# A fused chain of six mixer layers on one core: other order of the first transfers, ki/wi with stationary weights, index scores inside a unit, transposes a unit later

## The chip, the cores and the metric

One core of a Trainium2 chip runs the whole program in one launch. Its engines are PE (TensorE), DVE (VectorE), ACT (ScalarE), POOL (GpSimd) and SP (SyncE, which here only issues transfers); each takes its own instructions in order, and they wait for each other by semaphores. The metric is the device time of the launch in microseconds, lower is better; several runs are given by their median.

## What is computed

256 tokens of width 1024, in float32, go through six layers; each adds its mixer's output to x, which is normalized first.

```python
def first_block(x, ...):                    # four layers: A, B, C, A
    for i in range(DEPTH):
        # A: short_conv_mixer, B: dsa_mixer, C: mla_mixer
        x = x + mixer(rmsnorm(x, norm), ...)
# then second_block: pooling_mixer, stick_breaking_mixer, rms_norm

def short_conv_mixer(xn, w_in, conv_w, conv_b, w_out):          # A
    bg, cg, hv, z = jnp.split(xn @ w_in, 4, axis=-1)
    u = cg * hv
    y = conv3(u) + conv_b                   # causal, depthwise, width 3
    return (bg * y * jax.nn.silu(z)) @ w_out

def dsa_mixer(xn, positions, w_in, q_norm, k_norm, w_out):      # B
    q, k, v, z, qi, ki, wi = jnp.split(xn @ w_in, cuts, axis=-1)
    q, k = rope(rmsnorm(q)), rope(rmsnorm(k))      # 16 heads of 64
    qi, ki = rope on the first 32 of 64            # 8 index heads, one ki
    rel = relu(einsum("qhd,sd->qhs", qi, ki)); score = einsum("qh,qhs->qs", wi, rel)
    # keys outside the visible chunks are masked, the 64 best scores per query are kept,
    # softmax attention over those keys
    return (o * jax.nn.silu(z)) @ w_out
```

## The kernel before

Weights are read once, in *units* of up to 2 MB. Unit u lands in `raw[u % 2]`, ACT writes its rounded high part `whi` (L409), DVE the remainder `wlo` (L779), each in two halves; PE adds three products per tile (high x high, high x low, low x high; `three`, L1503). `landed`, `hi_ready`, `lo_ready` and `unit_done` count these steps. x stands in `xT` (128 x 8 x 256) with the parts `xh` and `xl` made by `renorm` on ACT and DVE. Units are numbered by `A0, B0, C0, A1, P0, S0 = 0, 10, 22, 36, 46, 62`.

Start. SP issues in this order: the identity, x, the constants `cst` (L363), a_norm, unit 0 in eight pieces (L333), twelve small inputs (L351 to 359), unit 1 (L326), then in a loop units 2 to 7, each when `lo_ready` says that its buffer is free. PE transposes x (L1593), unit 0 runs with `x_wait(0)`, then the sum of squares over the width (`square_sums`, which waits for DVE's L835 to L837), then unit 1; units 2 to 7 are a loop of two steps. DVE's list is renorm(0) with unit 0's splits, unit 1's splits, token_squares(0), factor(0). POOL waits for positions and `cst_in`, then works out the arguments of sine and cosine in a chain of small operations (`angles`, L1354 to L1368; two passes of 96 columns, then two of 256) and signals `angle_ready` four times. ACT's list is renorm(0), unit 1's splits, root(0), `angle_ready` 2 and two Sin (L492), `angle_ready` 4 and two Sin (L496), and then the conv layer's steps, each of which copies cg from PSUM, splits the unit after next and gates; so unit 2's high half follows L496.

Layer B's projections are one hand-ordered list on each engine. Units B0 (qi), B0+1 (ki and wi, 72 columns), B0+2 and B0+3 (k and q, first heads), B0+4 and B0+5 (k and q, second heads), B0+6 and on (v, z) are made by `token_unit` (L1632), with x stationary and 512 (or 72) columns of weights moving, so that results have a token per partition. ACT scales them to SBUF (`token_raw`), squares them (`token_squares`), DVE does the sine part of rope (`token_turn`) and the sums of squares by head (`token_sums`), POOL the cosine part (`token_rope`), PE transposes the heads back (`turn_tokens`, L1656), ACT copies them out (`token_out`). `spread(1)` puts the tokens' factors on all partitions (r, read by DVE at L856). ki is scaled by ACT (L560), rotated by DVE (L1017 to L1022), transposed by PE (L1731) and copied by ACT (L564). The eight index scores follow B0+3: PE multiplies, ACT takes the relu (L574), DVE adds it weighted to `score` (L1035). `half_factor` makes the heads' factors, `top64` picks keys by eight rounds of max and replace for each half of the queries, and the softmax over heads starts after half_factor(1), with units B0+7 to B0+9 filled in between heads.

## Time and profile before

| | us |
|---|---|
| runs of the kernel | 1076.1, 1081.18, 1084.76; median 1081.18 |
| the profiled execution | 1085.21, of which the span of the core is 1083.4 |
| PE matmul busy | 1013.5 (94%) |
| DVE busy | 649.3 (60%) |
| ACT busy | 498.0 (46%) |
| POOL busy | 337.4 (31%) |

The span is what the profiler sees from the first to the last instruction, at a mean granted PE clock of 0.951 of full speed; 1.8 us of the device time lie outside it. Busy shares are means over stages of different kinds; what a stage is limited by is read from its waits.

### The profile page before, as it was taken

Reading aid. Unit: us, or ns where it says so; the run is one execution under the profiler, and the core shown is the slowest. Engines: PE = TensorE matmul, PEld = TensorE weight load, DVE = VectorE, ACT = ScalarE, POOL = GpSimd, SP = SyncE. Lnnn points to the kernel's source line nnn. Section 1 sums busy time; section 2 is a strip of 40 time slices with the busy share of each in tenths; the row PEclk is TensorE's granted clock in tenths of the full one; section 3 lists DMA queues with packets and bytes.
Section 4 is the critical chain, followed back from the end, with each engine's and each line's share of the span. In section 5 each row is a group of like instructions: output and inputs, shape, how many; then the busy total and the mean of one; then the engine's idle time right before and its main releaser. Section 6 shows DMA issues by size and latency. Waiting matters only on the chain.

```text
span 1083.4 us, 17563 instructions
## 1 busy us (share of the span) xinstructions
PE 1013.5 (94%) x7165; PEld 935.1 (86%) x7165; DVE 649.3 (60%) x998; ACT 498.0 (46%) x666; POOL 337.4 (31%) x270
## 2 busy tenths in 40 slices
PE   4799999899989989988999999899999999999798
PEld 4799998687759989755899999899999997988698
DVE  3477756895674554458457766677655644555632
ACT  3444345446663434427354336324444336474621
POOL 7944212441110310532143333776400200132400
PEclk8999998899979999759999999999999999999998
DMA  8668445322333313423067754434664462424400
GB/s 230 152 156 232 155 148 175 129 105 78 125 109 103 98 50 97 173 61 79 6 170 184 204 174 172 160 122 164 218 235 158 169 214 92 155 79 155 156 1 39
DMA packets 127526, 148.49 MB, mean 137 GB/s; under 512 B 12595, under 2 KB 83520, under 8 KB 127456
## 3 DMA queue, kind: packets, MB, share of 16 engines
q1 hardware_dynamic: 127008, 146.39, 42.1%
q0 software_dynamic: 448, 1.12, 0.4%
q8 instruction: 50, 0.82, 0.3%
q14 instruction: 20, 0.16, 0.0%
HBM read 146.44 MB, written 1.05 MB: 136 GB/s over the span
## 4 chain that ended last, share of the span: by engine, by line
PE 62%; DVE 8%; ACT 5%; POOL 3%; issue 3%; DVEq 0%; ACTq 0%; POOLq 0%
PE acc L1501 38%; PE aux L1501 23%; POOL arena L1374 1%; DVE wlo L779 1%; POOL arena L1375 1%; POOL arena L1373 1%; PE aux L1798 1%; ACT whi L417 1%; ACT arena L447 1%; DVE wlo L788 1%; DVE score L1056 1%; DVE work L1098 1%; DVE top L1055 1%; DVE sqy L989 0%; DVE arena L871 0%
## 5 line engine op out<-in xcount | busy, mean ns | idle before, releaser
L779 DVE TENSOR_TENSOR wlo<-raw,whi 128x2048 fp32r<-128x2048 f32 (+4 forms) x132 | 295.2, 2264 | 145.4 <-ACT whi L409 143.6
L1501 PE MATMUL acc<-xh,whi 128*128 128x256 f32 (+1 forms) x1200 | 346.0, 288 | 12.3 <-DVE wlo L779 10.1
L1501 PE MATMUL acc<-xl,whi 128*128 128x256 f32 (+1 forms) x1200 | 342.8, 286 | 0.0
L1501 PE MATMUL acc<-xh,wlo 128*128 128x256 f32 (+1 forms) x1200 | 342.7, 286 | 0.0
L409 ACT ACTIVATE whi<-raw 128x2048 fp32r<-128x2048 f32 (+4 forms) x132 | 215.1, 1661 | 118.1 <-PE aux L1501 66.5
L1501 PEld LDWEIGHTS acc<-xh,whi 128*128 128x128 f32 (+1 forms) x1200 | 233.3, 194 | 16.5 <-DVE wlo L779 10.4
L1501 PEld LDWEIGHTS acc<-xl,whi 128*128 128x128 f32 (+1 forms) x1200 | 233.6, 195 | 0.0
L1501 PEld LDWEIGHTS acc<-xh,wlo 128*128 128x128 f32 (+1 forms) x1200 | 233.4, 194 | 0.0
L1501 PE MATMUL aux<-yh,whi 128*128 128x256 f32 x384 | 108.9, 284 | 0.0
L1501 PE MATMUL aux<-yh,wlo 128*128 128x256 f32 x384 | 108.7, 283 | 0.0
L1501 PE MATMUL aux<-yl,whi 128*128 128x256 f32 x384 | 108.7, 283 | 0.0
L1445 POOL CAST yh<-ytmp 128x256 fp32r<-128x256 f32 x24 | 19.7, 822 | 232.5 <-DVE ytmp L1293 129.3
L1501 PE MATMUL acc<-whi,xh 128*128 128x512 f32 (+1 forms) x192 | 76.6, 399 | 3.6 <-DVE arena L871 1.5
L1501 PE MATMUL acc<-wlo,xh 128*128 128x512 f32 (+1 forms) x192 | 74.9, 390 | 0.0
L1501 PE MATMUL acc<-whi,xl 128*128 128x512 f32 (+1 forms) x192 | 74.8, 390 | 0.0
L1501 PEld LDWEIGHTS aux<-yh,whi 128*128 128x128 f32 x384 | 73.7, 192 | 0.3 <-issue 0.3
L1501 PEld LDWEIGHTS aux<-yl,whi 128*128 128x128 f32 x384 | 73.7, 192 | 0.0
L1501 PEld LDWEIGHTS aux<-yh,wlo 128*128 128x128 f32 x384 | 73.7, 192 | 0.0
L788 DVE TENSOR_TENSOR wlo<-raw,whi 128x1024 fp32r<-128x1024 f32 x48 | 58.4, 1218 | 0.4 <-ACT whi L417 0.3
L1501 PE MATMUL aux<-arena 64*128 64x128 f32 (+2 forms) x224 | 55.2, 382 | 2.5 <-ACT relu L574 1.6
L1373 POOL TENSOR_TENSOR arena<-arena 128x1024 f32<-128x1024 f32 x5 | 12.0, 2409 | 137.5 <-ACT arena L447 137.5
L417 ACT ACTIVATE whi<-raw 128x1024 fp32r<-128x1024 f32 x48 | 50.1, 1045 | 0.0
(283 smaller groups left out, 1724.8 us busy)
## 6 DMA issues: line engine op xcount, KB each, us to landing
raw<-in_a_w_in SPq DMA_DIRECT2D x60, 512.0 KB, 6.5
raw<-in_sb_w_in SPq DMA_DIRECT2D x48, 512.0 KB, 5.7
raw<-in_b_w_in SPq DMA_DIRECT2D x36, 512.0 KB, 5.2
raw<-in_pool_w_in SPq DMA_DIRECT2D x32, 512.0 KB, 5.8
raw<-in_a_w_out SPq DMA_DIRECT2D x16, 512.0 KB, 4.8
raw<-in_pool_w_out SPq DMA_DIRECT2D x16, 512.0 KB, 4.9
raw<-in_sb_w_out SPq DMA_DIRECT2D x16, 512.0 KB, 5.2
raw<-in_c_w_in SPq DMA_DIRECT2D x12, 512.0 KB, 5.4
```

The costliest lines, as they stand in the source:

```text
L409: A(whi[b][:, lo:hi], raw[b][:, lo:hi], ACT.Copy).then_inc(hi_ready, 1)
L417: ins = A(whi[u % 2][:, c * q:c * q + c], raw[u % 2][:, c * q:c * q + c], ACT.Copy)
L447: A(arena[:, 4 * n:4 * n + 4, :], xT[:, 4 * n:4 * n + 4, :], ACT.Square)\
L779: TT(wlo[b][:, lo:hi], raw[b][:, lo:hi], whi[b][:, lo:hi].bitcast(F32), ALU.subtract)\
L788: ins = TT(wlo[u % 2][:, c], raw[u % 2][:, c], whi[u % 2][:, c].bitcast(F32), ALU.subtract)
L1055: me.link(V.max(top8[:, :], s))
L1056: me.link(V.match_replace(s, top8[:, :], s, TAKEN))
L1098: ins = V.tensor_tensor_reduce(L[:, lo:hi], S[:, lo:hi], bias[:, lo:hi], -1.0, 3.0e38, ALU.add, ALU.min, st[:, n:n + 1])
L1373: me.link(TT(arena[:, 0:4, :], arena[:, 0:4, :], arena[:, 4:8, :], ALU.add))
L1374: me.link(TT(arena[:, 0:2, :], arena[:, 0:2, :], arena[:, 2:4, :], ALU.add))
L1445: nc.gpsimd.tensor_copy(hi, ytmp[:, :]).then_inc(sem("yh_ready"), 1)
L1501: return nc.tensor.matmul(out_, lhsT, rhs, start=start, stop=stop, skip_group_check=True)
```

## The change

- The first transfers. x comes in two halves of its width; unit 0 and unit 1 in eight tiles of 128 rows x 512 columns each, with a semaphore for each pair; the constants between unit 0's and unit 1's tiles; unit 2 goes to a third buffer (`raw_third`) without a wait; unit 3 follows when unit 1's low parts are done. The thirteen small inputs are issued by ACT. ACT and DVE split units 0 and 1 by quarters, between the parts of renorm; token_squares(0) stands ahead of unit 1's splits. PE transposes x as its halves come.
- ki and wi with stationary weights: B0+1 becomes a plain `unit` with 72 columns of weights stationary and all 256 tokens moving; ACT copies the result (`kif`), PE transposes it back at the fifth step of B0+2, and ACT scales it as before.
- `spread(1)` goes from B0+1 into B0+2, and DVE's copy of it behind B0+3's first split.
- The transposes of ki and of the index heads go into B0+3; the index scores go into B0+4, a head per step; `turn_tokens(1)` goes from behind the scores into B0+5, `turn_tokens(2)` and `(3)` into B0+6. On ACT and DVE the splits of B0+5 and the sums of unit 2 of the heads go between the eight scores; `token_out` of each pair stands a unit later.

```diff
+        raw_third = at("raw_third", [P, SLOT], F32, arena_at + 32 * tile_bytes)
+        kif = at("kif", [72, T], F32, arena_at + 44 * tile_bytes)
...
                 if u0 == 0:
-                    dst = slot(0, 8, 512)
-                    for k, signal in ((0, sem("first_half")), (4, landed[0])):
-                        for s in range(4):
-                            sp.dma_start(dst[:, k:k + 4, s * P:s * P + P], src[s][:, k:k + 4, 0:P]).then_inc(signal, 16)
-                    small_inputs(False)
-                    step(1, 1, None)
+                    for k in range(8):
+                        first_tile(0, k).then_inc(sem(f"first_in{k // 2}"), 16)
+                    sp.dma_start(cst[:, P:C_COLS], a["constants"][:, P:C_COLS]).then_inc(sem("cst_in"), 16)
+                    for k in range(8):
+                        first_tile(1, k).then_inc(sem(f"second_in{k // 2}"), 16)
+                    whole(raw_third, 2, landed[0])
+                    step(1, 3, 4)
...
             sp.dma_start(ident, a["constants"][:, C_ID:C_ID + P]).then_inc(sem("ident_in"), 16)
-            for t in range(NT):
-                sp.dma_start(xrow[:, t, :], a["x"][0, t * P:(t + 1) * P, :]).then_inc(sem("x_in"), 16)
-            sp.dma_start(cst[:, P:C_COLS], a["constants"][:, P:C_COLS]).then_inc(sem("cst_in"), 16)
-            sp.wait_ge(sem("grow_clear"), 1)
-            small_inputs(True)
+            for half in range(2):
+                c = slice(512 * half, 512 * half + 512)
+                for t in range(NT):
+                    sp.dma_start(xrow[:, t, c], a["x"][0, t * P:(t + 1) * P, c]).then_inc(sem(f"x_in{half}"), 16)
...
+            act.wait_ge(sem("grow_clear"), 1)
+            small_inputs(True)
+            small_inputs(False)
+            def first_quarter(u, q):
+                c = slice(1024 * q, 1024 * q + 1024)
+                act.wait_ge(sem(f"first_in{q}" if u == 0 else f"second_in{q}"), 32)
+                A(whi[u][:, c], raw[u][:, c], ACT.Copy).then_inc(sem("first_hi") if q % 2 == 0 else hi_ready, 1)
...
-                        if m == 0 and n == 3:
-                            act.wait_ge(sem("first_half"), 64)
-                            split_half(0, 0, half_cut(0)[0])
+                        if m == 0 and n % 2:
+                            first_quarter(0, n // 2)
...
             renorm(0, G_A)
-            split(1)
+            for q in range(4):
+                first_quarter(1, q)
             root(0)
...
             split(B0 + 2, (1,))
+            act.wait_ge(unit_done, B0 + 2)
+            A(kif[:, :], acc[0:72, 2, 0:T], ACT.Copy).then_inc(sem("ki_flat"), 1)
             split(B0 + 3, (0,))
-            act.wait_ge(unit_done, B0 + 2)
+            act.wait_ge(sem("ki_row"), 1)
             for t in range(NT):
...
             split(B0 + 3, (1,))
+            token_raw(1)
+            split(B0 + 4, (0,))
             act.wait_ge(sem("ki_turned"), 1)
             A(arena[:, 36, :], aux[:, 0, 0:T], ACT.Copy).then_inc(sem("ki_out"), 1)
             token_out(0)
-            token_raw(1)
-            split(B0 + 4, (0,))
             token_squares(1)
             split(B0 + 4, (1,))
+            token_raw(2)
             for h in range(8):
...
                 if h == 1:
-                    token_raw(2)
-            split(B0 + 5, (0,))
-            token_squares(2)
-            token_out(1)
-            split(B0 + 5, (1,))
+                    split(B0 + 5, (0,))
+                if h == 3:
+                    token_squares(2)
+                if h == 5:
+                    split(B0 + 5, (1,))
...
             renorm(0, G_A)
-            split(1)
             token_squares(0)
+            for q in range(4):
+                first_quarter(1, q)
...
-            token_turn(0)
             split(B0 + 2, (1,))
+            token_turn(0)
             split(B0 + 3, (0,))
+            spread_copy(1)
             dve.wait_ge(sem("ki_raw"), 2)
...
             token_turn(1)
+            split(B0 + 4, (1,))
             token_sums(1)
-            split(B0 + 4, (1,))
+            token_turn(2)
             for h in range(8):
...
-            split(B0 + 5, (0,))
-            token_turn(2)
-            token_sums(2)
-            half_mean(0)
-            split(B0 + 5, (1,))
+                if h == 2:
+                    split(B0 + 5, (0,))
+                if h == 4:
+                    token_sums(2)
+                    half_mean(0)
+                if h == 6:
+                    split(B0 + 5, (1,))
             half_factor(0)
...
-            token_unit(B0 + 1, spread_at(1, 6))
+            unit(B0 + 1, [(acc[0:72, 2, 0:T], 0, 72)], xh, xl)
...
+            def ki_rows(k):
+                if k == 2:
+                    spread(1)
+                if k == 4:
+                    taken("ki_flat", 1)
+                    for t in range(NT):
+                        ins = nc.tensor.transpose(acc[:, 3, 72 * t:72 * t + 72], kif[:, t * P:t * P + P],
+                                                  ident[0:72, 0:72])
+                    ins.then_inc(sem("ki_row"), 1)
+            def ki_turn(k):
+                if k == 2:
+                    taken("ki_done", 1)
...
+                if k == 4:
+                    turn_tokens(0)
...
+            token_unit(B0 + 2, ki_rows)
+            taken("ki_raw", 2)
+            token_unit(B0 + 3, ki_turn)
             taken("tok_raw", 4)
-            token_unit(B0 + 4)
-            turn_tokens(2)
+            token_unit(B0 + 4, index_scores)
             taken("tok_raw", 6)
-            token_unit(B0 + 5)
-            turn_tokens(3)
+            token_unit(B0 + 5, turn_at({2: 1}))
             taken("tok_raw", 8)
-            token_unit(B0 + 6)
+            token_unit(B0 + 6, turn_at({2: 2, 6: 3}))
```

## Rows read from the trace of the kernel before

**Rows 1.** Waits of PE: line waited for: us in total, times, longest us.

```profile
PE acc L1501 <- DVE wlo L779: 11.6, 5, 7.0
PE aux L1501 <- DVE arena L837: 4.3, 1, 4.3
```

**Rows 2.** Timeline of PE, unit 2's first matmul: start us, us, what, [idle before].

```profile
55.15 0.39 PE L1501 MATMUL acc<-xh,whi 128*128 128x256 f32 x1 [3.08 <-DVE wlo L779]
```

**Rows 3.** Windows: us, PE, PEld, DVE, ACT, POOL busy (instructions), PEclk, DMA share, GB/s.

```profile
55.15:149.00 93.85, 93.85 (x769) 93.85 (x770) 66.82 (x77) 40.57 (x45) 30.48 (x29) 0.98 0.59 173
...
160.20:167.80 7.60, 6.99 (x54) 6.88 (x54) 3.67 (x9) 6.87 (x7) 0.00 (x0) 0.80 0.51 192
167.80:181.60 13.80, 13.80 (x58) 11.36 (x59) 10.49 (x13) 4.44 (x8) 7.04 (x4) 0.86 0.59 194
181.60:192.70 11.10, 11.10 (x51) 8.94 (x49) 7.15 (x8) 6.76 (x8) 4.03 (x3) 1.00 0.36 139
...
202.40:241.00 38.60, 36.65 (x163) 29.77 (x161) 36.43 (x80) 18.85 (x25) 16.46 (x12) 0.96 0.32 109
```

**Rows 4.** Timeline of ACT ahead of unit 2.

```profile
49.97 0.72 ACT L496 ACTIVATE table<-work 128x256 f32<-128x256 f32 x2 [9.17 <-POOL work L1368]
...
50.86 1.91 ACT L409 ACTIVATE whi<-raw 128x2048 fp32r<-128x2048 f32 x1
```

**Rows 5.** Timeline of POOL, the chain of angles.

```profile
9.91 0.40 POOL L1351 CAST arena<-table 128x256 f32<-128x256 int32 x1 [5.27 <-DMA pos_i<-in_positions]
...
22.42 2.15 POOL L1364 TENSOR_TENSOR work<-work,ang 128x96 f32<-128x96 f32 x1
...
25.19 0.39 POOL L1364 TENSOR_TENSOR work<-work,ang 128x96 f32<-128x96 f32 x1
...
27.21 0.41 POOL L1358 TENSOR_SCALAR arena<-arena 128x256 f32<-128x256 f32 x1
...
38.94 0.86 POOL L1367 TENSOR_SCALAR work<-work 128x256 f32<-128x256 f32 x1
...
41.03 0.41 POOL L1358 TENSOR_SCALAR arena<-arena 128x256 f32<-128x256 f32 x1
...
48.87 1.07 POOL L1368 TENSOR_SCALAR work<-work 128x256 f32<-128x256 f32 x1
```

**Rows 6.** Unit 0's eight pieces, first 40 us: issue ns, landing; GB/s by microsecond.

```profile
L333 SPq DMA_DIRECT2D raw<-in_a_w_in x8: 825/862/3312, 3.5 to 12.4; - x8
DMA to landing us min/median/max: 5.3/7.8/8.1
GB/s 0 22 154 328 176 180 307 303 156 303 339 307 291 288 292 290 227 28 9 96 320 331 292 289 290 291 289 292 289 291 289 289 300 230 25 8 87 324 330 289
```

**Rows 7.** DVE's splits by line, 9.9 to 50 us, and two of them by timeline.

```profile
L779 DVE TENSOR_TENSOR wlo<-raw,whi 128x2048 fp32r<-128x2048 f32 x4 | 9.8, 2465 | 7.1 <-ACT whi L409 7.1
29.69 5.17 DVE L779 TENSOR_TENSOR wlo<-raw,whi 128x2048 fp32r<-128x2048 f32 x2 [5.37 <-ACT whi L409]
```

**Rows 8.** Timeline of PE in layer B: spread, B0+2's first matmul, kis transposes.

```profile
164.17 0.69 PE L1501 MATMUL aux<-cst,rT 128*128 128x128 f32 x4
...
167.80 0.77 PE L1501 MATMUL acc<-whi,xh 128*128 128x512 f32 x1 [0.61 <-DVE wlo L779]
...
180.62 0.38 PE L1731 MATMUL aux<-cst,kis 128*128 128x128 f32 x2
```

**Rows 9.** Timeline of ACT in layer B: B0+2's first high half.

```profile
162.04 1.91 ACT L409 ACTIVATE whi<-raw 128x2048 fp32r<-128x2048 f32 x1
```

**Rows 10.** Timeline of DVE in layer B: splits, half_factor(0) and the end of half_factor(1).

```profile
165.36 2.29 DVE L779 TENSOR_TENSOR wlo<-raw,whi 128x2048 fp32r<-128x2048 f32 x1
...
185.55 2.29 DVE L779 TENSOR_TENSOR wlo<-raw,whi 128x2048 fp32r<-128x2048 f32 x1 [7.12 <-ACT whi L409]
...
211.48 0.19 DVE L841 TENSOR_TENSOR hf<-hf 128x32 f32<-128x32 f32 x1
...
245.42 0.17 DVE L1011 TENSOR_SCALAR nf<-hf 128x16 f32<-128x16 f32 x1
```

More of the change, by code:

```diff
@@ L585, in _ @@
             token_squares(3)
-            token_out(2)
+            token_out(1)
             split(B0 + 6, (1,))
@@ L828, in renorm @@
                                 .then_inc(sem("xg_ready"), 1)
-                    if m == 0 and c in (2, 4):
-                        split(0, (c // 4,))
+                    if m == 0 and c:
+                        first_quarter(0, c - 1)
             def token_squares(m):
```

142 lines of the change are left out of this document (84 added, 58 removed).

## The prediction

> **What bounds the kernel now.** I read the waits of PE (TensorE) first, since PE is busy nearly all the time and the change is about what it waits for: its matmuls wait 11.6 us for VectorE's low halves of weights (wlo, L779), once for 7.0, and 4.3 us for the sum of squares (L837) [rows 1]. All but a little of it lies in the first 60 us, one of the two places that the diff touches; the other is layer B's projections, 149 to 252 us. Then I read both places by timeline and windows.
>
> Start. Unit 2, the first turn of the conv loop, starts at 55.15 after 3.08 us of idling [rows 2], and from there to 149 us PE is busy without a hole [rows 3]: what comes later there is not caught up, and what comes sooner ahead of unit 2 counts only if unit 2 moves. So: what lets unit 2 start? PE waits for wlo, wlo for the whi that ACT (ScalarE) starts at 50.86, and ACT had idled 9.17 us in front of the Sin at L496, for POOL's L1368 [rows 4]. That is the end of POOL's chain of angles for the rotary tables: it starts at 9.91, when positions and constants have landed, and its last clamp, 48.87 with 1.07 us, ends at 49.94 [rows 5]. From there to 55.15 are 5.2 us: two Sin, the copy of cg, one whi, one wlo. Neither the weights' transfers nor units 0 and 1 set the start of unit 2; POOL does.
>
> Layer B. From 202.4 to 241 us VectorE (DVE) is busy 36.43 of 38.60 us, while PE has 2 us to spare [rows 3]. DVE's list runs nearly without a hole from the split at 185.55, before which it idles 7.12 us for ACT, to the end of half_factor(1) at 245.6 [rows 10], and POOL's last rope and PE's last transposes of the stage hang on that. ACT's whi for that split stands behind token_raw(1), which waits for PE to end B0+2, about 180.75 (what follows B0+2 starts at 180.62 [rows 8], overlapping its last matmul). So the stage is worth what DVE's list starts sooner, and not what PE saves.
>
> **Start, part by part.** The weights of units 0 and 1 come by tiles and are split by quarters, token_squares(0) goes ahead of unit 1's splits, unit 2 gets a buffer of its own, ACT issues the small inputs. By this PE can start unit 0 up to the 7.0 us sooner and lose the 4.3 ahead of unit 1, and end unit 1 near 52.07 - 11.3 = 40.8. All of it lies ahead of unit 2, whose whi stands on ACT behind L496 as before; the diff leaves that order and POOL's program alone. So I cost these parts at nothing: the cover is POOL's chain. Without it they are worth 55.15 - 40.8 = 14.4 us. ACT's 13 small issues fall where ACT has nothing to do.
>
> One move touches the chain. The constants (cst_in), for which POOL waits ahead of its first instruction, are issued on SP's queue right behind x; in the new order they come behind x and the eight tiles of unit 0, and in this trace that queue's transfers land in the order of issue. Upper bound: x, unit 0, POOL's small loads and the constants are the bytes that had landed when the last piece of unit 0 came, issued at 12.4 with 5.3 us to landing: 17.7 [rows 6]. Lower bound: these 3.9 MB at the 290 KB/us that the queue holds from 12 us on, counted from 2.3 us, give 15.7 [rows 6]. Some of the slow microseconds of x (176, 180) will stay: I take 16.5. POOL starts 16.5 - 9.9 = 6.6 us later.
>
> The chain also gets shorter, since it is stretched where DVE splits. The pass from 27.21 to 41.03 took 13.8 us, 0.9 of it an instruction that the next pass lacks (38.94); that next pass, with no split beside it, took 8.9, from 41.03 to 49.94 [rows 5]. So 4.0 us went to the 5.17 us of two splits [rows 7], 0.77 for each us; an addition of 0.39 took 2.15 under another split [rows 5]. Before, 9.8 us of splits (four halves) lay beside the chain [rows 7]; after, the last quarter of unit 0 and the four of unit 1, 5 x 1.22 = 6.1, a quarter being half of 9.8 / 4. Saved 3.7 x 0.77 = 2.8; if the additions of the squares, beside the chain in both kernels, bear half of the loss, 1.4. I take 2.2. The chain ends 4.4 us later, at 54.3; unit 2 starts at 59.6.
>
> The Trainium skill, in SBUF — State Buffer, section SBUF: two separate sides, has it that a DVE operation with two SBUF inputs and a GpSimd operation that reads SBUF exclude one another for a whole instruction. The 2.15 us in place of 0.39 agrees. By it a us of split costs a whole us, 3.7 would be saved, and the chain end 2.9 us later; the 0.77 measured shows that part of a split meets no POOL instruction.
>
> Clock: PE will idle some 19 us ahead of unit 2. After the 3.08 us of before the lower clock of 1.2 GHz already shows: 0.98 over 93.85 us [rows 3], a loss of 1.9. After a longer hole it may be between nothing and as much again; I take 0.6. **Start: +5.0 us**, from +2 (lands at 15.7, all 3.7 saved) to +8.
>
> **Layer B, part by part.** ki and wi with stationary weights: 24 matmuls over 256 tokens for 48 of 72 columns. The old ones and the spread fill 6.99 us at a clock of 0.80 [rows 3]; one starts each 0.12 us at the full clock, so 24 take 2.9 and end at 163. B0+2 can't start that much sooner, since it needs its first low half: ACT's whi runs from 162.04 for 1.91 [rows 9], and DVE's wlo, 2.29, was held to 165.36 behind the copy of the spread row [rows 10], which moves back. New: 163.95 + 2.3 = 166.25, against 167.80 [rows 8], so 1.55 gained. Now PE idles 163 to 166.25, a hole like that at 52; I count 1.7 us for the clock, about the 0.14 x 13.8 = 1.9 that B0+2 loses before [rows 3]. Into B0+2 come the spread, at most 0.69 [rows 8], 0.45 between starts, and two new transposes of ki, near the 0.38 of those of kis [rows 8]. B0+2, a unit of 11.1 [rows 3], ends at 166.25 + 11.1 + 0.45 + 0.35 + 1.7 = 179.85, 0.9 sooner; without the fall of the clock 2.6.
>
> Added on ACT: the copy of ki and the wait for ki_row, which PE gives near 172.5. Queued behind it are the scaled ki and wi and B0+3's second split, which PE needs at 185, and DVE's rotation of ki at 174: hidden.
>
> Index scores inside B0+4, transposes a unit later: PE's 8 us of scores (192.7 to 200.7) go between matmuls, and PE gains some 10 us by the end of B0+6. DVE's list keeps its length: the same splits, turns, sums, scores and top64 in another order. So PE will wait for DVE ahead of B0+7 instead. What moves is the start of DVE's list: before, the split comes 4.8 us after the end of B0+2 (180.75 to 185.55); the turned ki and token_out(0) now stand behind token_raw(1) and the whi, 1.5 us of ACT, so it comes 3.3 after. Holes: the new list has one of about 2.6 us, ahead of B0+4's second split, whose whi waits for the transposes at k = 4 of B0+3; the old one has about as many around the scores, where each waited for a relu. I take them as equal. **Layer B: -0.9 - 1.5 = -2.4 us**, from -4.1 (no fall of the clock) to +1 (holes of 3.4 more).
>
> **Sum.** +5.0 - 2.4 = +2.6 us. On the profiled execution of 1085.2 us (span 1083.4) that is 1087.8; that execution lies 4.0 above 1081.2, the median of the runs shown, so against these I forecast 1083.8. A change within 1% (10.8 us) is about what a measurement of this kernel can't tell from none.
>
> **Rivals.** (1) Unit 2 does not wait for the angles and follows unit 1 at 40.8: 1081.2 - 14.4 - 2.4 = 1064. For it: every other input of unit 2 is there by then. Against: the 9.17 us and the order on ACT [rows 4]. 5%.
>
> (2) The constants overtake the tiles and land near 10 as before: start 0 to +0.6, in all 1079. Against: order of landing in this trace. 10%. The Trainium skill, in DMA: Bandwidth & Descriptors, section Queues, rings and completion order, says that an engine consumes a ring's descriptors in order; by that rule this rival falls, as in the trace.
>
> (3) Slower: the constants land with unit 1's tiles, which are issued right behind them and compete for the same engines. Each us past 16.5 is a us of the end; 1% is passed from 16.5 + 8.2 = 24.7 on. Unit 1's 2.1 MB take 7.2 us at 290 KB/us; shared evenly, the constants land near 24, in all 1091, and with a slow x past 1092. Against: order of issue. 7% over 1%, 6% short of it.
>
> (4) DVE's list gets more holes: ACT stands in token_raw(3) until PE transposes at k = 2 of B0+5, and B0+6's split with it. By the order above DVE comes there about 2.4 us after the whi, so this decides only from 2.4 us on; with 5 us it costs 3, in all 1087. 12%.
>
> My forecast: 60%. Faster by over 1% is (1), 5%; slower is (3), 7%; the rest, 88%, within 1%. The terms' bounds, with the 4 us that the runs shown scatter to either side, give 1076 to 1092.
>
> **What would show it.** POOL's first cast starts at 15.7 to 17.7 and the Sin of the table near 54; PE's unit 0 starts near 12, unit 1 ends near 41, and a hole of near 19 us stands ahead of unit 2; DVE is busy over 90% from the scores to the softmax, and PE waits ahead of B0+7. I am wrong in the start if unit 2 comes before 56 or the hole is missing, and in layer B if PE and not DVE ends the stage.

## The result, and the profile after

The changed kernel takes 1094.4 us (median of 4, 1091.8 to 1096.1) against 1079.7 of the kernel before beside it: 1.0117 of its time, 95% interval 1.0078 to 1.0156. It is slower by 1.2%, beyond the upper end of the forecast, 1092. The profiled execution took 1096.07 us (span 1094.3), 10.9 more than the profiled one of before, which itself lies 4 to 5.5 us above its medians. Between the two traces the loss stands in three places: +7.2 us at the end of the conv loop, +8.6 at the end of half_factor(1) in layer B, +10.9 from layer C's projections on.

**Start.** TensorE by timeline, the first matmuls of units 0 and 2 (start us, us, what, [idle before]):

```profile
14.78 0.58 PE L1548 MATMUL acc<-xh,whi 128*128 128x256 f32 x1 [3.21 <-DVE wlo L817]
...
61.77 0.58 PE L1548 MATMUL acc<-xh,whi 128*128 128x256 f32 x1 [20.65 <-DVE wlo L807]
```

Unit 0 starts at 14.78 (forecast near 12) and unit 1 ends at 41.1, as forecast, but unit 2 waits 20.65 us and starts at 61.77 instead of 55.15 [rows 2]: 6.6 later. ScalarE's timeline says for what:

```profile
56.60 0.72 ACT L519 ACTIVATE table<-work 128x256 f32<-128x256 f32 x2 [18.90 <-POOL work L1415]
...
57.49 1.90 ACT L434 ACTIVATE whi<-raw_third 128x2048 fp32r<-128x2048 f32 x1
```

Its Sin had idled 18.90 us for GpSimd (9.17 before [rows 4]), and GpSimd's timeline shows the chain of angles:

```profile
18.77 1.27 POOL L1398 CAST arena<-table 128x256 f32<-128x256 int32 x1 [14.14 <-DMA cst<-in_constants]
...
55.49 1.07 POOL L1415 TENSOR_SCALAR work<-work 128x256 f32<-128x256 f32 x1
```

It starts at 18.77, 8.9 later than before, held by the constants, and ends at 56.56, 6.6 later; it is 2.2 us shorter (37.8 against 40.0 from [rows 5]). The transfers of the first 40 us (GB/s by microsecond; KB and us from issue to landing) and the constants' issue by line:

```profile
GB/s 0 34 167 236 145 138 240 318 280 357 308 289 286 285 291 304 330 322 293 291 291 283 295 284 294 274 311 298 286 225 326 181 268 304 311 301 289 290 252 32
...
cst<-in_constants SPq DMA_DIRECT2D x1, 311.5 KB, 5.4
```

```profile
L346 SPq DMA_DIRECT2D cst<-in_constants x1: 814/814/814, 13.3 to 13.3; - x1
```

The constants are issued at 13.25 and have all landed 5.4 later, at 18.6. By windows (columns as in [rows 3]; units 0 and 1 first):

```profile
14.78:41.12 26.34, 26.34 (x202) 25.94 (x202) 16.53 (x27) 13.42 (x18) 19.99 (x30) 1.00 1.04 266
61.77:66.46 4.69, 4.69 (x22) 4.69 (x23) 2.85 (x4) 1.15 (x1) 2.13 (x7) 0.50 0.00 0
66.46:156.07 89.61, 89.61 (x749) 89.61 (x749) 64.07 (x74) 39.53 (x44) 28.34 (x22) 1.00 0.62 181
173.60:187.90 14.30, 14.29 (x55) 11.59 (x56) 9.61 (x14) 5.19 (x8) 4.95 (x4) 0.81 0.43 148
200.02:219.42 19.40, 19.40 (x81) 12.71 (x81) 17.35 (x27) 10.19 (x17) 5.90 (x4) 1.00 0.32 109
```

Unit 2's first 4.69 us run at 0.50, the lower of the clock's two levels (1.2 GHz), the loop behind them at full clock: with the 6.6 us the conv loop ends 7.2 later.

**Layer B.** TensorE by timeline, B0+2's first matmul and the four products of one head's index scores:

```profile
173.60 0.77 PE L1548 MATMUL acc<-whi,xh 128*128 128x512 f32 x1 [3.25 <-DVE wlo L807]
...
200.02 0.92 PE L1548 MATMUL aux<-arena 64*128 64x128 f32 x4
```

B0+2 starts 1.4 us earlier than before, counted from the end of the conv loop, but takes 14.30 us at a clock of 0.81 (fourth row of the windows); and one head's scores take 0.92 us, so that unit B0+4 lasts 19.4 us (fifth row). VectorE by timeline, its list from the first half of B0+4's split to half_factor(0):

```profile
191.18 2.29 DVE L807 TENSOR_TENSOR wlo<-raw,whi 128x2048 fp32r<-128x2048 f32 x1 [3.67 <-ACT whi L434]
...
198.18 2.59 DVE L807 TENSOR_TENSOR wlo<-raw,whi 128x2048 fp32r<-128x2048 f32 x1 [3.38 <-ACT whi L434]
...
206.49 0.75 DVE L1080 SCALAR_TENSOR_TENSOR score<-relu,wi,score 128x128 f32<-128x128 f32 x2 [0.80 <-ACT relu L601]
...
216.23 0.75 DVE L1080 SCALAR_TENSOR_TENSOR score<-relu,wi,score 128x128 f32<-128x128 f32 x2 [0.76 <-ACT relu L601]
...
220.11 0.19 DVE L879 TENSOR_TENSOR hf<-hf 128x32 f32<-128x32 f32 x1
```

The list waits 3.38 us for B0+4's second half and 0.80 and 0.76 us for scores. By windows the same stretch, first before, then after:

```profile
185.55:211.48 25.93, 24.35 (x105) 18.61 (x105) 23.33 (x34) 13.86 (x22) 10.28 (x6) 0.87 0.24 83
```

```profile
191.18:220.11 28.93, 28.93 (x127) 20.36 (x126) 23.41 (x33) 14.35 (x23) 9.88 (x6) 1.00 0.33 118
```

The work is the same, 23.33 and 23.41 us; the waits are 2.6 before and 5.5 after. The list starts 1.56 us earlier (191.18 less 7.19, against 185.55 [rows 10]) and ends 1.45 later; half_factor(1) ends at 254.23 (its last line, 254.06 with 0.17), 8.6 later than before [rows 10].

### The profile page after: what moved, and what is told of

Read it like the earlier page. It is cut to its first block, busy times and chain, and to the rows that moved or that the text cites. A ratio compares the mean times of both kernels' runs of the same rounds, so it can differ in the third digit from the quotient of the medians.

```text
span 1094.3 us, 17520 instructions
## 1 busy us (share of the span) xinstructions
PE 1012.9 (93%) x7143; PEld 931.5 (85%) x7143; DVE 646.5 (59%) x1002; ACT 499.3 (46%) x671; POOL 332.7 (30%) x270
## 4 chain that ended last, share of the span: by engine, by line
PE 62%; DVE 8%; ACT 4%; POOL 3%; issue 3%; DVEq 0%; ACTq 0%; POOLq 0%
PE acc L1548 38%; PE aux L1548 23%; POOL arena L1421 1%; POOL arena L1422 1%; POOL arena L1420 1%; PE aux L1875 1%; DVE wlo L807 1%; ACT whi L442 1%; ACT arena L468 1%; DVE wlo L826 1%; DVE score L1103 1%; DVE work L1145 1%; DVE top L1102 1%; DVE stat L1149 0%; ACT vS L627 0%
## 5 line engine op out<-in xcount | busy, mean ns | idle before, releaser
L807 DVE TENSOR_TENSOR wlo<-raw,whi 128x2048 fp32r<-128x2048 f32 (+5 forms) x126 | 280.0, 2250 | 140.7 <-ACT whi L434 138.8
L434 ACT ACTIVATE whi<-raw 128x2048 fp32r<-128x2048 f32 (+5 forms) x126 | 203.8, 1649 | 113.8 <-PE aux L1548 66.1
L1548 PE MATMUL acc<-whi,xh 128*128 128x512 f32 x176 | 72.4, 411 | 6.2 <-DVE wlo L807 3.3
L1548 PE MATMUL acc<-whi,xl 128*128 128x512 f32 x176 | 69.7, 396 | 0.0
L1548 PE MATMUL acc<-wlo,xh 128*128 128x512 f32 x176 | 69.7, 396 | 0.0
```

The costliest lines, as they stand in the source:

```text
L434: A(whi[b][:, lo:hi], (raw_third if third else raw[b])[:, lo:hi], ACT.Copy).then_inc(hi_ready, 1)
L807: TT(wlo[b][:, lo:hi], (raw_third if third else raw[b])[:, lo:hi], whi[b][:, lo:hi].bitcast(F32), ALU.subtract).then_inc(lo_ready, 1)
L1548: return nc.tensor.matmul(out_, lhsT, rhs, start=start, stop=stop, skip_group_check=True)
```

## The experiments

All times are medians, with the ratio to the kernel before run beside them (its medians: 1081.3, 1082.6, 1083.3 and 1079.9 in the four groups of runs) and its 95% interval. "The stage" is layer B from the first output product of the conv layer to the end of half_factor(1) in the profiled execution: 119.8 us before, 121.2 after. One profile of a kernel is one execution: with the old layer B and the angles in their old place the stage takes 119.7 to 119.9 us in four profiles, with the new layer B as it is 118.6 to 121.2, again in four (after, e_layerB_only, e_layerB_again, e_cst_early).

**1. The constants alone: e_cst_early.** In the changed kernel they are issued right behind x.

```diff
                         first_tile(0, k).then_inc(sem(f"first_in{k // 2}"), 16)
-                    sp.dma_start(cst[:, P:C_COLS], a["constants"][:, P:C_COLS]).then_inc(sem("cst_in"), 16)
...
+            sp.dma_start(cst[:, P:C_COLS], a["constants"][:, P:C_COLS]).then_inc(sem("cst_in"), 16)
             conv_layer(A0, 0)
```

> The changed kernel with the constants' transfer issued right behind x, ahead of unit 0's tiles; nothing else differs. Theory (the start's loss is the constants' place in the queue alone): they land near 11 instead of 18.6 us, GpSimd's first cast starts near 11, its chain of some 38 to 40 us ends near 49 to 51 instead of 56.6, unit 2 starts near 54 to 56 instead of 61.8; the whole is 6 to 8 us faster than the changed kernel (1094), 0 to 0.3% over before. The tiles of units 0 and 1 land some 2 us later, which nothing sees, since TensorE waits 20 us ahead of unit 2 anyway. Rival (the loss is made by the other parts of the start, the halves of x, the small inputs on ScalarE, the quarters' subtractions beside GpSimd's chain): unit 2 stays near 60 to 62 us and the time near 1094.

Measured: 1088.3 us, 1.0056 (1.0032 to 1.0080), 6.1 less than the changed kernel. GpSimd and TensorE by timeline:

```profile
11.32 0.40 POOL L1398 CAST arena<-table 128x256 f32<-128x256 int32 x1 [6.68 <-DMA cst<-in_constants]
...
50.10 1.07 POOL L1415 TENSOR_SCALAR work<-work 128x256 f32<-128x256 f32 x1
```

```profile
56.37 0.58 PE L1548 MATMUL acc<-xh,whi 128*128 128x256 f32 x1 [14.51 <-DVE wlo L807]
```

The chain starts at 11.3 and ends at 51.2, unit 2 starts at 56.4. The place of this one transfer is worth some 6 us, as the theory has it. The 0 to 0.3% over before that it gave for the whole was too low: this kernel has the new layer B in it, whose cost experiment 3 shows. Its trace holds a second finding. TensorE by windows from B0+2's first to its last product, VectorE by timeline and windows from the first half of B0+4's split to half_factor(0):

```profile
167.93:179.51 11.58, 11.58 (x54) 9.62 (x55) 10.35 (x14) 5.20 (x8) 5.01 (x4) 1.00 0.53 183
```

```profile
182.90 2.29 DVE L807 TENSOR_TENSOR wlo<-raw,whi 128x2048 fp32r<-128x2048 f32 x1 [3.34 <-ACT whi L434]
```

```profile
182.90:211.84 28.94, 28.94 (x127) 20.36 (x126) 23.43 (x34) 14.36 (x23) 9.88 (x6) 1.00 0.34 122
```

Behind the same hole of 3.25 us B0+2 ran at full clock in this execution, and VectorE's list starts 4.16 us earlier than before, counted from the first output product of the conv layer; but its waits are 5.5 us, as in the changed kernel, and the stage takes 118.6 us.

**2 and 3. The two halves of the change: e_start_only, e_layerB_only.** The diff is applied in part: all of it but its pieces in layer B, and these pieces alone (the lists from split(B0+2) on, the late spread, kif). Of the second:

```diff
-            token_unit(B0 + 1, spread_at(1, 6))
+            unit(B0 + 1, [(acc[0:72, 2, 0:T], 0, 72)], xh, xl)
...
-            token_unit(B0 + 4)
-            turn_tokens(2)
+            token_unit(B0 + 4, index_scores)
```

> The kernel before with the new start alone (first transfers, small inputs on ScalarE, quarters for units 0 and 1, the third unit's own buffer); layer B is that of before. Theory (the +10.9 us of the two profiled runs are start +7.2, layer B +1.5, the phase of the clock in layer C +2.2): unit 2 near 61.8, the end of the conv loop 7 us later than before, 0.6 to 0.7% slower than before, and 1.5 to 3 us faster than the changed kernel. Rival (layer B does gain its 2.4 us as forecast and the rest is lost further on): slower than the changed kernel by about 2 us.

> The kernel before with the new layer B alone (ki/wi with stationary weights, index scores inside unit B0+4, transposes a unit later); the start is that of before. Theory: the scores' loop is paced by TensorE at one head in 2.4 us, unit B0+4 takes 19 us, and the end of half_factor(0) lies 1 to 1.5 us later than in the kernel before: 0.1 to 0.2% slower. By the forecast's working it would be 2.4 us earlier: 0.2% faster. If the phase of the clock windows in layer C goes with the shift, up to 2.2 us more either way.

Measured: start alone 1090.8, 1.0068 (1.0036 to 1.0100); layer B alone 1086.2, 1.0053 (1.0027 to 1.0078), and 1087.0, 1.0061 (1.0036 to 1.0087) in a later run, e_layerB_again. The two ratios multiply to 1.012, the whole of the change. The start's loss is what the trace shows. Layer B's, 5 to 7 us, is more than the 1.5 us of the stage: that expectation missed. In the profile of the later run the stage takes only 120.2 us.

**4. The start with the constants early and the old layer B: e_start_cst_early**, experiment 1's edit in e_start_only.

> The new start with the constants' transfer right behind x, and layer B of the kernel before. Theory (the constants' place is the whole of the start's loss, the other parts of the start neither gain nor lose, since unit 2 waits for the angles in any case): GpSimd's first cast near 11.3 instead of 9.9 us, its chain 2 us shorter, unit 2 within 1.5 us of the 55.2 us of before: 1081 to 1084, within 0.3% of before. Rival (the other parts of the start cost something as well, such as the clock before unit 2, since TensorE waits 14 instead of 3 us there): 1086 to 1088.

Measured: 1082.8, 1.0023 (0.9994 to 1.0052), unit 2 at 56.21. Nothing else in the new start costs or gains anything that shows.

**5. The angles for layer C later: e_angles_late.** In the changed kernel GpSimd's two wide passes move from the chain to layer B, and ScalarE's two Sin go behind the first half of B0+3's split (not shown), with a load of its function tables of 1.28 us on either side.

```diff
-            me.link(TS(arena[:, 25, :], arena[:, 24, :], cst[:, C_INV + 1:C_INV + 2], None, ALU.mult))
-            angles(arena[:, 25, :], arena[:, 26, :], arena[:, 27, :], lambda s: work[:, s, 0:T])
...
             conv_layer(0)
+            me.link(nc.gpsimd.tensor_copy(arena[:, 24, :], table[:, 1, :].bitcast(I32)))
+            me.link(TS(arena[:, 25, :], arena[:, 24, :], cst[:, C_INV + 1:C_INV + 2], None, ALU.mult))
+            late_angles(((0, 0.25),))
             token_squares(1)
+            late_angles(((1, 0.0),))
```

> The changed kernel with the wide pair of angle passes (128x256, for layer C's table) taken out of GpSimd's chain ahead of the conv loop and put around the token sums of layer B, and ScalarE's two Sin passes for that table put behind the first half of unit B0+3's split. Theory (ScalarE's Sin behind the angles is the one wait ahead of unit 2, and its split follows at once): GpSimd's chain ends near 37, Sin at 37.3, unit 2's first half is split by 40 to 41, unit 2 starts within 3 us of unit 1's end near 41, no half clock at 46 to 66; some 18 to 21 us less at the start, of which up to 5 may be given back in layer B where the passes run beside VectorE: 1074 to 1080, under the kernel before. Rival (something else also holds unit 2, such as the landing of its tiles at 33 us plus a split, or the root of the first renorm): unit 2 starts later than 46 us.

Measured: 1070.7, 0.9897 (0.9856 to 0.9939): 23.7 us less than the changed kernel, 1% under the kernel before and below the range expected. ScalarE and TensorE by timeline:

```profile
37.81 0.46 ACT L515 ACTIVATE trig<-work 128x96 f32<-128x96 f32 x2 [5.89 <-POOL work L1415]
```

```profile
42.73 0.39 PE L1554 MATMUL acc<-xh,whi 128*128 128x256 f32 x1 [0.56 <-DVE wlo L808]
```

Unit 2 starts at 42.73 after 0.56 us of idling. No other input of it was late; the chain of angles was all that kept the new start's gain.

**6. The late angles with the old layer B, and with the old start too: e_late_oldB, e_before_late.**

> The kernel with the late angles (1070.7 us, unit 2 right behind unit 1), but with layer B of the kernel before: only the new start and the late angles are left. From the two runs of one part alone (new layer B alone 1086.2 against 1081.3 of before, new start alone 1090.8 against 1094.4 of both) the new layer B costs 3.5 to 5 us; if that holds whatever the start is, this kernel takes 1066 to 1067 us. If the cost is only what the profile shows up to half_factor(0), 1.5 us, it takes 1069. By the forecast's working (the new layer B gains 2.4) it would take 1073.

> The kernel before with nothing but the late angles: the wide passes of GpSimd's chain around layer B's token sums, ScalarE's two Sin passes for layer C's table behind unit B0+3's split. It tells what the new start is worth once the angles are no longer what unit 2 waits for. Theory: unit 1's subtractions no longer stand beside the wide passes, its end moves from 52.1 to 47 to 50, unit 2 follows it at once instead of at 55.2: 5 to 8 us faster than before, 1073 to 1076, and the new start is then worth a further 7 to 10 us (late angles with the old layer B: 1066 to 1067). Rival (the late passes cost more in layer B than they give): 1080 or more.

Measured: 1069.0, 0.9877 (0.9832 to 0.9922), and 1075.2, 0.9944 (0.9915 to 0.9972). With the late angles the new start is worth 6 us (1075.2 to 1069.0); without them it lost 7. The new layer B costs 1.6 us here (1070.7 against 1069.0), less than the 3.5 to 5 expected and, with intervals of 4 us each side, not told apart from nothing. The two Sin stand behind the second half of B0+3's split in these two kernels, and VectorE's list starts 1.6 us later than before with them, so the two layers B are not compared in quite the same surroundings.

**7. The scores in pairs: e_late_pair.**

```diff
+            def index_scores(k):
+                if k % 2 == 0:
+                    index_score(k)
+                    index_score(k + 1)
```

> The kernel with the late angles, and in unit B0+4 the index scores of two heads together at every second step (heads 0 and 1 at step 0, 2 and 3 at step 2, ...) instead of one head at every step; the same instructions otherwise. Theory: two heads' products next to each other take 0.93 us together, as in the kernel before, because head h and h+1 stand on different halves of the rows and overlap, where one head alone takes 0.92: the eight heads cost 3.7 instead of 7.4 us of TensorE, unit B0+4 takes 15.5 to 16 instead of 19.4 us, VectorE's score loop is no longer paced by TensorE, and half_factor(0) ends 2 to 3.5 us earlier: 1067 to 1069. Rival (the overlap in the kernel before had another cause, or the loop is paced by VectorE and ScalarE): a pair takes 1.8 us, nothing changes, 1070.7.

Measured: 1070.7, 0.9905 (0.9869 to 0.9941), no change. TensorE by timeline, first this kernel, then before:

```profile
178.50 0.93 PE L1554 MATMUL aux<-arena 64*128 64x128 f32 x8
...
182.31 0.93 PE L1554 MATMUL aux<-arena 64*128 64x128 f32 x8
```

```profile
192.71 0.93 PE L1501 MATMUL aux<-arena 64*128 64x128 f32 x8
```

Two heads take 0.93 us, as long as one head alone, and B0+4 ends 3.3 us earlier; but half_factor(0) ends only 1.3 earlier, since VectorE's list then runs without a wait from the scores on, and the time does not move at all (see 12). The overlap was right, its worth was not. The Trainium skill, in TensorEngine Tiling (Array Packing), section Key Properties, says that tiles of the array work independently and in parallel; heads h and h+1 stand on different halves of the rows, and the trace agrees, 0.93 us for eight products against 0.92 for four.

**8. The scores ahead of the unit: e_late_outside.**

```diff
-            token_unit(B0 + 4, index_scores)
+            for h in range(8):
+                index_scores(h)
+            token_unit(B0 + 4)
```

> The kernel with the late angles, and the eight heads' index scores ahead of unit B0+4 instead of inside it, as in the kernel before; the order on ScalarE and VectorE stays the new one. Theory (the place inside the unit is what costs, since VectorE's loop then gets a head each 2.44 us): the scores come at VectorE's pace, some 9 to 10 us for eight heads, the unit's 48 products follow in 11 to 13 us, half_factor(0) ends up to 2 us earlier than with the scores inside, 1068 to 1070.7. Rival (TensorE's time sets the layer): TensorE stands still some 2 to 4 us between the heads, the unit ends 2 to 3 us later and so does the layer: 1072 to 1074.

Measured: 1078.2, 0.9967 (0.9940 to 0.9994), 7.5 us worse than inside, more than either expectation. TensorE by timeline:

```profile
181.28 3.91 PE L1554 MATMUL aux<-arena 64*128 64x128 f32 x12 [2.38 <-ACT relu L602]
188.08 1.65 PE L1554 MATMUL aux<-arena 64*128 64x128 f32 x4 [2.90 <-ACT relu L602]
```

It stands 2.4 and 2.9 us between the heads, since the other work in VectorE's new list now stands between them, and B0+4 ends 5 us later, its first 4.9 us at a granted clock of 0.50. half_factor(0) does come earlier, by 3.1 us (1.6 of it because B0+2 ran at full clock here), but half_factor(1) 4.8 later, so the end of half_factor(0) alone does not tell what the layer takes. The place inside the unit is needed by the new lists; it is not what costs.

**9. The hole ahead of B0+2: e_late_fill.** 24 products that nobody reads fill it.

```diff
+            for n in range(24):
+                mm(acc[:, 3, 0:T], xh[:, n % NK, 0:P], xh[:, n % NK, :], True)
             taken("tok_raw", 2)
             token_unit(B0 + 2, ki_rows)
```

> The kernel with the late angles, and 24 products of 128x256 on TensorE into a bank that nobody reads, between units B0+1 and B0+2, where TensorE stands still for 3.25 us (they leave the result as it is). It tells what this hole costs by the clock. Theory: the hole is what makes the clock fall to half there (6.8 us in the changed kernel, 3.4 in the one with the late angles); with the hole filled B0+2 starts at the same time but takes 11.2 instead of 12.6 us at full clock, so that B0+2 and B0+3 end 1.4 to 2.8 us earlier; VectorE's list behind them, which waits 3.4 us for unit B0+4's second split, starts earlier by as much: 1068 to 1070 against 1070.7. Rival (VectorE's list from the scores on sets the layer's end, and its start hangs on other things): the clock stays full but the time does not move.

Measured: 1071.1, 0.9908 (0.9872 to 0.9945), no change in the median. B0+2 by windows, first without the filling, then with it:

```profile
153.00:166.16 13.16, 13.16 (x54) 10.74 (x55) 9.82 (x14) 8.47 (x12) 6.46 (x6) 0.87 0.47 161
```

```profile
153.03:164.60 11.57, 11.57 (x54) 9.57 (x55) 10.49 (x14) 8.48 (x12) 6.52 (x6) 1.00 0.53 183
```

Filled, B0+2 takes 11.57 us at 1.00 instead of 13.16 at 0.87, and the stage is 1.6 us shorter. In all four profiles with this hole filled (experiment 11 has the others) B0+2 ran at 1.00; in the eight with it unfilled it ran at 0.80 to 0.88 six times and at 1.00 twice (e_cst_early, e_late_outside). So the fall goes with the hole, but the hole does not bring it each time. The gain, 2.4 us at layer C's first use of the rotary table, is gone within layer C (see 12).

**10. The second half of B0+4's split earlier: e_late_best**, with the pairs.

```diff
-            split(B0 + 4, (0,))
+            split(B0 + 4)
             act.wait_ge(sem("ki_turned"), 1)
...
-            split(B0 + 4, (1,))
```

> The kernel with the late angles and the scores in pairs, and on ScalarE the second half of unit B0+4's split directly behind its first half instead of behind ki's copy, token_out(0) and token_squares(1). Theory (the 3.4 us in which VectorE waits for that half come from its place behind token_out(0), which waits for TensorE's transposes inside B0+3): VectorE's wait of 3.4 us shrinks by 1 to 2.5 us, half_factor(0) ends 1 to 2.5 us earlier than with the pairs alone and 2 to 4 us earlier than with the late angles alone: 1067 to 1069.5. Rival: VectorE then waits for the raw copies of B0+3 instead, which come when that unit ends, and nothing moves: 1070.7.

Measured: 1069.8, 0.9893 (0.9854 to 0.9931), 0.9 less than the late angles alone. VectorE by timeline:

```profile
172.44 2.28 DVE L807 TENSOR_TENSOR wlo<-raw,whi 128x2048 fp32r<-128x2048 f32 x1
...
178.56 1.57 DVE L1031 TENSOR_TENSOR sqy<-sqy,qk_tab 128x256 f32<-128x256 f32 x1 [2.65 <-ACT sqy L549]
```

The split now follows at once, but VectorE waits 2.65 us for the raw copies of B0+3 instead: three quarters of the hole has only moved, as the rival had it.

**11. The holes by themselves: e_layerB_fill1, e_layerB_fill3, e_late_best_fill.** The new layer B on the old start, with the first hole filled as in 9, and with 19 and 28 further products ahead of B0+7 and of the last transposes; and the same three in e_late_best.

```diff
                             taken("tok_raw", 10)
+                            for n in range(19):
+                                mm(acc[:, 2, 0:T], xh[:, n % NK, 0:P], xh[:, n % NK, :], True)
...
                         taken("v_ready", 2)
+                        for n in range(28):
+                            mm(acc[:, 1, 0:T], xh[:, n % NK, 0:P], xh[:, n % NK, :], True)
                         turn_tokens(4)
```

> The new layer B alone on the start of before, the same kernel as in the earlier run of it, for a comparison on the same chip as the two with filled holes: 0.3 to 0.8% over before again, 1086 to 1088.

> The new layer B alone on the start of before, with 24 products of 128x256 that nobody reads in TensorE's hole of 3.25 us ahead of unit B0+2. Theory (the hole lets the clock fall to half, and the fall costs 2.6 us of the stage up to the end of half_factor(1)): full clock through B0+2 and B0+3, the stage from the first output product of the conv layer to the end of half_factor(1) takes 118.6 to 118.9 instead of 121.2 us, and the whole is 2 to 3 us faster than without: 1083 to 1085. Rival (what layer B costs is the order of its lists): no more than 0.5 us.

> The same with all three holes filled: 24 products ahead of B0+2, 19 ahead of B0+7, 28 ahead of the last transposes of layer B. Theory (the clock is the whole of layer B's loss beyond its order): no half clock from the conv layer to the first heads of the softmax, the heads start 1 to 3 us earlier than with the first hole alone filled, and the whole is 4 to 6 us faster than without any filling: 1081 to 1082, as before or a little less. Rival (the loss lies behind the softmax, where the code is the same and a stretch of it takes 681 to 691 us in one execution or another): as with the first hole alone, 1083 to 1085, or no gain at all.

> The fastest order of the new layer B on the new start with the late angles (scores in pairs, the second half of unit B0+4's split directly behind the first), with all three holes filled as well. If the clock is what takes the gain of that order away, 1065 to 1067 against 1069.8 without the filling; if the loss lies behind the softmax, 1069 to 1070 again.

Measured: 1087.0 without, 1084.4 with one hole filled, 1.0029 (1.0001 to 1.0056), 1082.6 with three, 1.0020 (0.9995 to 1.0045). B0+2 by windows, without and with:

```profile
165.41:179.20 13.79, 13.79 (x57) 11.28 (x58) 9.61 (x14) 5.48 (x9) 4.94 (x4) 0.88 0.45 153
```

```profile
167.02:178.60 11.58, 11.58 (x54) 9.58 (x55) 10.30 (x14) 5.19 (x8) 5.00 (x4) 1.00 0.52 183
```

The medians fall by 2.6 and 4.3 us with work that nobody needs, near what the theory gave. Taken directly, twelve executions against twelve, with intervals from resampling them, the 4.3 us of all three holes is clear of noise (1.6 to 7.9), the 2.6 of the first alone is not (-0.7 to 5.5). In the profile the first step shows: B0+2 runs at 1.00 and the stage takes 118.7 us, 1.1 less than before the change, against 121.2 and 120.2 in the two profiles without filling. With all three, layer B's loss falls from 0.6 to 0.2%. Of the hole ahead of the last transposes 2.1 us were left in the profile, behind which the clock still fell (0.50 from 252 to 256 us); so the mechanism of the second step, 1.8 us, is not shown. The lowest median of all is that of e_late_best_fill, 1067.4, 0.9867 (0.9827 to 0.9907): 27 us under the changed kernel, 1.3% under the kernel before, with an interval that overlaps those of e_late_best (0.9893) and of e_late_oldB (0.9877).

**12. What one execution is worth: before_again.**

> The kernel before, unchanged, with a profile of another execution: the profile of before took 1085.2 us where the median of its executions is 1081 to 1082.5. It tells how much of that is the place of the clock windows. Theory: the same instructions in the same order, the same start of unit 2 within 1 us, and half-clock stretches at other places or of other lengths (a sum that differs by some 7 us or more when the times differ by 4); a difference of the two traces grows at those places and nowhere else.

Measured: 1084.3 us, unit 2 0.9 later and the end 1.2 us earlier than in the profile of before; the two run 0.9 to 1.1 apart until 1010 us, 1.5 apart until 1072, and change sides only in the last 10. So it shows the mechanism weakly. The other profiles show it well. From the first use of layer C's rotary table on VectorE to the last row the instructions and their order are the same in all 18 profiles, yet this part takes 681.1 to 690.9 us. By windows the two ends of that range, e_start_cst_early and then e_cst_early, each first in layer C alone:

```profile
392.48:469.07 76.59, 72.86 (x479) 64.43 (x478) 41.41 (x56) 30.80 (x43) 26.86 (x17) 0.85 0.44 127
392.48:1073.55 681.07, 651.25 (x4803) 611.27 (x4802) 401.67 (x553) 309.39 (x391) 202.96 (x128) 0.96 0.42 137
```

```profile
394.35:477.00 82.65, 77.10 (x479) 67.05 (x478) 40.06 (x57) 30.69 (x43) 26.87 (x17) 0.81 0.40 118
394.35:1085.22 690.87, 659.39 (x4803) 617.49 (x4802) 403.26 (x554) 309.34 (x391) 201.53 (x128) 0.95 0.41 135
```

The same 4803 matmuls take 651.25 us at a mean clock of 0.96 and 659.39 at 0.95, and layer C's stretch alone differs by 6.1 us, 0.85 against 0.81. Matched product by product, e_late_fill is 2.4 us ahead of e_angles_late at the start of this part and 0.2 ahead at 440 us, and e_late_pair loses its lead in the last 20 us. So in these executions the gains of experiments 9 and 7 were lost where the code is the same; that this is also what moves the medians, and single executions of a kernel 10 us apart, is likely and not shown. What decides the mean over executions of one kernel stays open: with the stage shorter than before, e_layerB_fill1 is still 0.3% slower.

## Why the prediction was wrong

**The mechanism of the start was right.** Unit 2 waits for GpSimd's chain, the tiles and quarters are hidden (unit 1's end was forecast at 40.8 and came at 41.1), the hole is 20.65 us, the order on ScalarE stayed. Experiment 5 takes the wide passes out of the chain and the hidden gain appears: 19 us at unit 2. Unit 1's end came right partly by luck: unit 0 started 3.9 us sooner and not 7.0, the 4.3 ahead of unit 1 went as forecast, and the missing part came from the clock, which no term had (units 0 and 1 took 26.3 us at 1.00, before 29.1 of TensorE's time at 0.86). Rival (1) did not come, since unit 2 waited for the angles. Rival (2) did not come either: the constants landed at 18.6, not near 10.

**The range was narrower than its terms.** Their bounds, -2.1 and +9 us with 4 to either side, give 1075 to 1094 and not 1076 to 1092; the measured 1094.4 lies at the end of that too.

**Mis-sized: the landing of the constants.** Forecast 16.5 with 17.7 as upper bound, measured 18.6, so that the chain started at 18.8: 2.3 us more than the sum has. The rest of the term is right: the chain 2.2 shorter (forecast 2.2), the clock 0.56 (forecast 0.6); that both came so close is luck in part, since 2.2 was taken between 1.4 and 2.8, and 0.6 between nothing and 1.9. By the Trainium skill's rule that the prediction cites (SBUF — State Buffer, section SBUF: two separate sides) 3.7 would have been saved; 2.2 were, nearer to the 2.8 that the price from the rows, 0.77, gives. The step that failed is the count of bytes. The 3.9 MB of the estimate are reached at 16.7 in the GB/s row, as forecast; by 18.64 the row adds up to 4.5 MB. But a transfer lands in sixteen parts, and the wait is for the last of them. By the trace's record of landings the parts of the constants land from 16.7 to 18.6, those of unit 1's first tile, issued 0.9 us later, from 17.5 on: the count of bytes comes out where the first part lands, 1.9 us ahead of the last. The upper bound took the constants to be among what had landed with unit 0's last piece. That piece was issued at 12.3 and landed at 17.7, both as before, and the constants, issued 0.9 us behind it, landed 0.95 behind it. The issue and the 5.3 us to landing [rows 6] would have given 18.6; the bytes did not. Rival (3), unit 1's tiles holding the constants back, does not show: the parts of unit 0's last two tiles, issued ahead of the constants, are spread over 2.9 us (14.8 to 17.7) as those of unit 1's first two behind them are (17.5 to 20.4), and the last parts of the three come in the order of issue, at 17.7, 18.6 and 20.4. The start was forecast at +5.0 and cost 7.2 in the trace and 0.68% alone.

The Trainium skill, in DMA: Bandwidth & Descriptors, section Queues, rings and completion order, has a ring of its own for each pair of queue row and engine; the spread of 2 us among the sixteen landings agrees with that, and the prediction read the order of one ring as an order of whole transfers.

**Wrong in sign: layer B.** Forecast -2.4, measured +1.45 in the stage of the changed kernel (0.84 less gained at the start of VectorE's list, 3.0 more for its length, 28.93 against 25.93 us) and 0.5 to 0.6% alone. Three steps, by the forecast's own terms:

- The start of VectorE's list: forecast 2.4 sooner, came 1.56 sooner. B0+2 started 1.4 sooner (1.55), and at full clock it takes 11.57 us (experiment 9; 11.9 by the forecast's terms), but behind the hole of 3.25 us, at a clock of 0.81, it took 14.30. The clock cost 2.7 instead of 1.7. Where it did not fall (e_cst_early) the list starts 4.16 sooner, as the forecast's bound without a fall, -4.1, has it.
- "I take them as equal", of the holes in the list: this is the step that failed. The work is equal, 23.3 and 23.4 us, as forecast; the waits are 5.5 against 2.6, and 5.5 in all eight profiles that have this list unaltered. At full clock, where the forecast gives -4.1, they leave -1.2 (e_cst_early, 118.6 against 119.8). The hole ahead of B0+4's second split was seen, at 2.6, and came at 3.38; not seen was that TensorE gives a head each 2.44 us inside the unit and makes the loop wait twice more, because four products on half of the rows take as long alone as eight do in pairs. Experiment 7 takes these 1.56 us away, and half_factor(0) comes 1.3 sooner.
- What TensorE saves becomes idle time, behind which the granted clock fell in most of the profiles (ahead of B0+2 in six of eight). The forecast priced this for the hole ahead of B0+2 alone; it had PE wait for VectorE ahead of B0+7, and gave that no price. There are three holes, of 3.25, 2.46 and 3.88 us (before, at other places of the layer's end, 1.96 and 2.36); filling them gives back 4.3 of 7.1 us (experiment 11). The price of the last two stood in no term of the sum.

The rest of the stage went as described: from the first score to half_factor(1), 204.3 to 254.3 us, VectorE is busy 46.4 of 50.0 us and ends the stage, and PE waits for it 2.45 us ahead of B0+7.

Rival (4) named the right place, VectorE's list, by another mechanism, a stand in token_raw(3); that did not come: half_factor(0) was followed by the rest of the list without a wait.

**Not in the sum at all: what lies behind.** 2.2 of the 10.9 us between the traces come from layer C, where the same work ran at another clock: the 399 products from its first use of the rotary table on take 56.55 us of TensorE's time at 0.90 before and 59.40 at 0.85 after. With 7.2 and 1.45 that makes the 10.9. The forecast's 4 us of scatter to either side cover it as chance. Layer B alone costs 3 to 7 us more than its stage (4.9 us with 1.4 in the stage's profile, 7.1 with 0.5). That it costs something is not chance, since both runs have intervals from 0.27% up; how much of it the holes make is shown only by the 4.3 us of filling them, and the rest stays open.

## What to carry to other kernels

Before reordering a start, ask of each consumer that is on the path (here GpSimd's chain) which transfer it needs first, and let that one go first, however small it looks among the weights; and ask what the path's last waiter really needs, since here half of the chain (19.4 of 37.8 us) served a layer that uses it 340 us later, and moving it made the reordering pay. A transfer is landed when the last of its sixteen parts is, so price it by its issue and the time to landing of its neighbours, not by the bytes ahead of it over the rate. When work is given another order on an engine that is the bound, count its waits one by one: two lists of the same work are not equal. Time saved on an engine that is not the bound turns into holes, and a hole of TensorE can have a price of its own in the clock of the work behind it.

## What the runs showed of the hardware

- Eight 64-row products, four on each half of the rows, take 0.93 us next to each other (e_late_pair and before); four on one half take 0.92 (after).
- Behind the same hole of 3.25 us B0+2 ran at a granted clock of 0.81 in one kernel (after, 14.30 us), of 0.87 in another (e_angles_late, 13.16) and of 1.00 in a third (e_cst_early, 11.58); with the hole filled by unread products at 1.00 (e_late_fill, 11.57).
- The sixteen parts of one transfer of 311.5 KB landed over 1.9 us (after, 16.7 to 18.6), while parts of the transfer issued behind it landed from 17.5 on.
- A part of the kernel with the same 4803 matmuls in the same order takes 681 to 691 us. Between the two ends TensorE's busy time differs by 8.1 us, at a mean clock of 0.96 and 0.95, and its idle time by 1.7. Differences of 1 or 2 us in one trace, at a place far from the end, say little about the time.
